# A hybrid decoder block on eight cores: the branch-gate tiles multiplied between the linear-key heads

## The chip, the cores and the metric

The kernel runs on the 8 cores of one Trainium2 chip. Each core computes 128 of the 1024 positions from its own copy of the inputs; nothing is exchanged. The metric is the time on the device, in microseconds, of the slowest core. A core has TensorE (matmuls; PE in the profile), VectorE (DVE), ScalarE (ACT), GpSimd (POOL), and queues that issue transfers, of which SyncE (SP) issues nearly all here.

## The reference

One decoder block, float32, D = 1024, 1024 positions:

```python
h = rmsnorm(x, norm1_g); proj = h @ w_in
aq, ak, av, gq, gk, gv, gr, glr, ga, gb = split(proj)
attn = dilated_attention_mixer(rope(aq), rope(ak), av)      # 3 groups of 4 heads
log_a = log_sigmoid(glr @ w_gate_lr + b_gate) / 16          # per head, per key channel
o = gla_chunked(gq, gk, gv, log_a)                          # 4 heads, keys 128, values 256
o = rmsnorm(o, gla_norm_g) * silu(gr)
mix = sigmoid(ga) * (attn @ w_branch_a) + sigmoid(gb) * (o @ w_branch_b)
x = x + mix @ w_out
g, u = split(rmsnorm(x, norm2_g) @ w_ffn_in)
x = x + (silu(g) * u) @ w_ffn_down
return rmsnorm(x, norm_f_g)
```

`ga` and `gb` are the branch gates, each 1024 wide. They are needed only where `mix` is formed, late in the kernel. `gr` is the output gate of the linear branch.

## The kernel before

**Precision and weight units.** Every large product is made of float32 data split in two: a high half (rounded to fp32r) and a low half (the rest). The weights come from DRAM as 170 units of 128 x 1024 floats (512 KB) in one fixed order, `PLAN`. A unit is loaded by SP into a slot (`raw`), rounded by ACT into `whi` (line 1048), and subtracted by DVE (line 1403) or by POOL (line 494) into `wlo`. Then TensorE multiplies high by high, high by low and low by high: three matmuls for each pair of 128 x 128 weights and columns. Which units POOL splits is the list `POOLED`; the others are DVE's. Each engine goes through its units in order, and only as far as the calls `round_until(n)` and `split_until(n)` in its own program say, between its other work. All programs are written out by hand; each engine takes its instructions in order.

**Slots.** A slot holds one unit. Until the values stage there are six; six more open when the decayed scores of all heads are split (`at_ready`), two more when the last gb unit is through. SP's load of a unit waits until the unit that had the slot has been multiplied.

**Order of the work.** (1) Queries, keys and values of the three attention groups, with softmax and combination. (2) The four linear-key heads, `gk0` to `gk3`: one unit each, all 1024 positions, 48 matmuls of 512 columns (`keys`, line 644), into two banks of the accumulator. In the middle of one, `gate_logits(h)` (line 801) makes the forget-gate logits of a later stage of the same or next head: in `gk1`, `gk2` and `gk3`, those of heads 1, 2 and 3, after the second of eight slabs. `decayed_scores(h)` (lines 844 to 857) follows a key later: scores of head 0 after gk1, of 1 after gk2, of 2 after gk3. (3) The gates of the core's own 128 positions: `gr0`, `gr1`, `ga0`, `ga1`, four units each (`own`, `token_unit`, lines 598 to 600), with the decayed scores of head 3 between the last two. (4) The values stage: eight times an X unit (`scores_times_x`, line 926) and a value unit (`times_values`, line 939); two units of gb0 or gb1 follow each of the value units 1 to 4. (5) The tail: branch products, mix, output product, feed-forward network, final norm.

**The chain of one linear head.** The logits of head h go to ACT (`soft_gate`: absolute value, relu, exp, ln, with table loads; lines 1204 to 1214), then to DVE (`log_decays`: a combination, two running sums, differences; lines 1590 to 1609), to POOL (`sum_chunks`, lines 520 to 533), to ACT (`decays_of_keys`, `decays_of_queries`: exponentials, lines 1223 to 1232), to DVE (`decay_keys`, `decay_queries`: the key's accumulator times the decays; lines 1619 to 1641) and to POOL (`level_keys`, lines 543 and 548). Then `decayed_scores(h)` can run, whose result DVE masks (`keep_causal`, line 1650), ACT rounds (`round_scores`, lines 1239 and 1243) and DVE splits (`split_scores`, lines 1656 and 1661). When the scores of all heads are split, the values stage can begin.

**Where these stand on POOL's queue.** Before: `split_until(FIRST["gk0"] + 2)` (gk1 and gk2), `level_keys(0)`, `sum_chunks(1)`, `split_until(LAST["gk3"])`, `level_keys(1)`, `sum_chunks(2)`, `level_keys(2)`, then the splits of two gr units around `sum_chunks(3)`, `level_keys(3)`, the rest.

## Time and profile before

| | |
|---|---|
| median of 2 runs | 493.25 us (491.81 to 494.70) |
| the profiled execution | 492.22 us |
| its span, slowest core | 489.7 us (cores: 483.1 to 489.7) |
| TensorE busy | 440.8 us, 90% |
| DVE busy | 347.0 us, 71% |
| ACT busy | 309.6 us, 63% |
| POOL busy | 146.5 us, 30% |
| DMA | 103.99 MB, mean 212 GB/s |

"Busy" is the time in which an engine works on an instruction; the span runs from the first instruction to the last. The end of a matmul is modelled, and matmuls overlap, so a high share of TensorE says that it had work, not that it ran at its best. The profile shows one execution, on its slowest core. A wait is put down to the event that came last, as far as the profile shows it.

### The profile page before, as it was taken

Reading aid. Unit: us, or ns where it says so; the run is one execution under the profiler, and the core shown is the slowest. Engines: PE = TensorE matmul, PEld = TensorE weight load, DVE = VectorE, ACT = ScalarE, POOL = GpSimd, SP = SyncE. Lnnn points to the kernel's source line nnn. Section 1 sums busy time; section 2 is a strip of 40 time slices with the busy share of each in tenths; the row PEclk is TensorE's granted clock in tenths of the full one; section 3 lists DMA queues with packets and bytes.
Section 4 is the critical chain, followed back from the end, with each engine's and each line's share of the span. In section 5 each row is a group of like instructions: output and inputs, shape, how many; then the busy total and the mean of one; then the engine's idle time right before and its main releaser. Section 6 shows DMA issues by size and latency. Waiting matters only on the chain.

```text
span 489.7 us, 5791 instructions; the slowest of 8 cores (483.1 to 489.7 us)
## 1 busy us (share of the span) xinstructions
PE 440.8 (90%) x2216; PEld 364.8 (74%) x2216; DVE 347.0 (71%) x389; ACT 309.6 (63%) x429; POOL 146.5 (30%) x115
## 2 busy tenths in 40 slices
PE   2979899799999999999976989999789799999993
PEld 2958787689887788888854878888566577777772
DVE  2568558960187285667699554673997999999985
ACT  3575469868623745676957554645837876586663
POOL 3000004504500025342374331240522544344340
PEclk9989999999999999998899899999999999999998
DMA  7986999746502111201185499998888889999911
GB/s 209 279 288 214 294 301 347 255 163 216 169 37 73 61 50 44 70 3 43 49 297 178 146 335 303 332 295 261 286 269 303 280 274 327 326 348 333 333 62 43
DMA packets 29402, 103.99 MB, mean 212 GB/s; under 512 B 3616, under 2 KB 3744, under 8 KB 29376
## 3 DMA queue, kind: packets, MB, share of 16 engines
q1 hardware_dynamic: 27504, 97.66, 60.9%
q10 hardware_dynamic: 1152, 4.19, 2.7%
q0 software_dynamic: 720, 1.77, 1.3%
q8 instruction: 17, 0.28, 0.3%
q14 instruction: 9, 0.07, 0.1%
HBM read 103.09 MB, written 0.52 MB: 212 GB/s over the span
## 4 chain that ended last, share of the span: by engine, by line
PE 49%; DVE 33%; DMA 8%; ACT 6%; issue 3%; SPq 0%; DVEq 0%; ACTq 0%
DVE wlo L1403 20%; PE ps L644 16%; DMA raw<-wstream 8%; PE ps L926 6%; ACT whi L1048 4%; PE ps L598 3%; PE ps L600 3%; PE ps L599 3%; PE ps L939 2%; PE ps L623 2%; PE ps L622 2%; PE ps L621 2%; PE ps L655 2%; DVE k L1444 1%; PE ps L847 1%
## 5 line engine op out<-in xcount | busy, mean ns | idle before, releaser
L1403 DVE TENSOR_TENSOR wlo<-raw,whi 128x1024 fp32r<-128x1024 f32 x135 | 210.1, 1589 | 53.7 <-ACT whi L1048 53.2
L1048 ACT ACTIVATE whi<-raw 128x1024 fp32r<-128x1024 f32 x170 | 169.5, 1054 | 40.1 <-DMA raw<-wstream 36.1
L494 POOL TENSOR_TENSOR wlo<-raw,whi 128x1024 fp32r<-128x1024 f32 x35 | 91.7, 2622 | 144.9 <-ACT whi L1048 144.9
L598 PE MATMUL ps<-wlo,h_hi 128*128 128x512 f32 x168 | 70.4, 419 | 20.2 <-DVE wlo L1403 16.8
L600 PE MATMUL ps<-whi,h_lo 128*128 128x512 f32 x168 | 67.3, 401 | 0.0
L599 PE MATMUL ps<-whi,h_hi 128*128 128x512 f32 x168 | 67.2, 400 | 0.0
L598 PEld LDWEIGHTS ps<-wlo,h_hi 128*128 128x128 f32 x168 | 32.8, 195 | 34.8 <-DVE wlo L1403 22.6
L459 POOL TENSOR_TENSOR ht_lo<-xt_raw,ht_hi 128x1024 fp32r<-128x1024 f32 x8 | 21.2, 2652 | 93.0 <-ACT ht_hi L1084 93.0
L600 PEld LDWEIGHTS ps<-whi,h_lo 128*128 128x128 f32 x168 | 32.5, 193 | 7.3
L599 PEld LDWEIGHTS ps<-whi,h_hi 128*128 128x128 f32 x168 | 32.8, 195 | 6.0
L644 PE MATMUL ps<-ht_lo,whi 128*128 128x512 f32 (+3 forms) x128 | 36.6, 367 | 0.0
L644 PE MATMUL ps<-ht_hi,whi 128*128 128x512 f32 (+3 forms) x128 | 35.9, 362 | 0.0
L644 PE MATMUL ps<-ht_hi,wlo 128*128 128x512 f32 (+3 forms) x128 | 35.6, 359 | 0.0
L644 PEld LDWEIGHTS ps<-ht_hi,whi 128*128 128x128 f32 x128 | 23.3, 192 | 3.4
L644 PEld LDWEIGHTS ps<-ht_hi,wlo 128*128 128x128 f32 x128 | 23.2, 191 | 3.4
L644 PEld LDWEIGHTS ps<-ht_lo,whi 128*128 128x128 f32 x128 | 22.5, 191 | 2.8
L926 PE MATMUL ps<-at_hi,wlo 128*128 128x512 f32 (+1 forms) x64 | 22.8, 356 | 0.0
L926 PE MATMUL ps<-at_hi,whi 128*128 128x512 f32 (+1 forms) x64 | 22.8, 356 | 0.0
L926 PE MATMUL ps<-at_lo,whi 128*128 128x512 f32 (+1 forms) x64 | 22.4, 350 | 0.0
L1364 ACT ACTIVATE silu_g<-ps,stats 128x256 f32<-128x256 f32 x11 | 5.2, 474 | 26.4 <-PE ps L600 26.4
L1015 PE MATMUL ps<-wlo,hid_hi 128*128 128x512 f32 x44 | 18.7, 424 | 2.3 <-DVE hid_lo L1793 0.9
L1017 PE MATMUL ps<-whi,hid_lo 128*128 128x512 f32 x44 | 17.3, 393 | 0.0
(268 smaller groups left out, 850.8 us busy)
## 6 DMA issues: line engine op xcount, KB each, us to landing
raw<-wstream SPq DMA_DIRECT2D x162, 512.0 KB, 6.3
xt_raw<-xt SPq DMA_DIRECT2D x8, 512.0 KB, 8.2
x_all<-xtok ACTq DMA_DIRECT2D x8, 512.0 KB, 4.7
raw<-xblk SPq DMA_DIRECT2D x8, 512.0 KB, 9.7
x_raw<-x3t SPq DMA_DIRECT2D x4, 256.0 KB, 8.7
x_sub<-xtok SPq DMA_DIRECT2D x2, 512.0 KB, 16.7
x<-xtok SPq DMA_DIRECT2D x1, 512.0 KB, 10.5
gain_sb<-gain SPq DMA_DIRECT2D x1, 512.0 KB, 11.6
```

Of the source, the lines that this page charges most:

```text
L459: pool.tensor_tensor(ht_lo[:, c, :], xt_raw[:, c, :], ht_hi[:, c, :].bitcast(F32), ALU.subtract)\
L494: pool.tensor_tensor(wlo[s][:, :], raw[s][:, :], whi[s][:, :].bitcast(F32), ALU.subtract)\
L598: pe.matmul(dst, x_hi[:, k, :], w_lo[:, kk, :], start=first, stop=False)
L599: pe.matmul(dst, x_hi[:, k, :], w_hi[:, kk, :], start=False, stop=False)
L600: mm = pe.matmul(dst, x_lo[:, k, :], w_hi[:, kk, :], start=False, stop=last)
L621: pe.matmul(bank(b), x_hi(k, t), w_lo[:, kk, :], start=(k == 0), stop=False)
L644: mm = pe.matmul(flat[:, at:at + m], a[:, kk, cols], x(k, at - h * width, m), start=at // HALF not in opened, stop=(k == KC - 1 and a is w ...
L926: mm = pe.matmul(dst[:, :, q:P], a[:, t, :], s[:, t, :, q:P], start=(t == 0 and s is at_lo), stop=(t == KC - 1 and a is x_lo), skip_group_ ...
L1015: pe.matmul(bank(4 + half), x_hi, w_lo[:, kk, :], start=first, stop=False)
L1017: mm = pe.matmul(bank(4 + half), x_lo, w_hi[:, kk, :], start=False, stop=last)
L1048: act.activation(whi[SLOT[u]][:, :], raw[SLOT[u]][:, :], ACT.Copy).then_inc(rounded, 1)
L1403: dve.tensor_tensor(wlo[s][:, :], raw[s][:, :], whi[s][:, :].bitcast(F32), ALU.subtract)\
```

## The change

The order of the units becomes: gk0, ga0, gk1, ga1, gk2, gb0, gk3, gb1, gr0, gr1, then X and value units with nothing between. So ga0 is multiplied between gk0 and gk1, ga1 after the decayed scores of head 0, gb0 after those of head 1, gb1 and gr0 after those of head 2, gr1 after those of head 3. The 24 gate units thus all stand ahead of the values stage, where before it was 16.

ACT copies each gate's raw sums, times the row's norm factor, into the free halves of the regions at 64 and 72 KB (`raw_a`, `raw_b`), and makes both sigmoids of 1024 columns when the fourth copy is done. Gate logits 2 and 3 are made after the fourth slab of the key and no longer after the second, since they share banks with a gate whose copy they wait for. Of the late slots two (36 and 44 KB) open after gk3, four when head 3's scores are split, two when the sigmoids are made. The list `POOLED` takes the four keys but gk0, and every fourth unit of a gate, from gk1 on. The programs of ACT, DVE and POOL are written in the new order; the diff, cut to its core:

```diff
@@ plan and slots
-WITH_VALUES = {c: [(f"gb{(c - 1) // 2}", (c - 1) % 2 * 2 + j) for j in range(2)] for c in range(1, 5)}
-    for h in range(HEADS):
+    for h, gate in enumerate(("ga0", "ga1", "gb0", "gb1")):
         add(f"gk{h}", 1)
-    for name in ("gr0", "gr1", "ga0", "ga1"):
+        add(gate, 4)
+    for name in ("gr0", "gr1"):
         add(name, 4)
...
-        plan.extend(WITH_VALUES.get(c, ()))
...
+        if n == FREED_BY_KEYS:
+            free.update({s: LAST["gk3"] for s in KEYS_SLOTS})
         if n == LATE:
-            free.update({s: LATE - 1 for s in range(EARLY_SLOTS, LATE_SLOTS)})
-        if n == LATEST:
-            free.update({s: LATEST - 1 for s in range(LATE_SLOTS, LAST_SLOTS)})
+            free.update({s: FIRST["gr1"] - 1 for s in SCORES_SLOTS})
+            free.update({s: LAST["gr1"] for s in GATES_SLOTS})
...
 POOLED = [n for n in range(FIRST["gk1"], UNITS)
-          if n <= LAST["gk3"] or n in (FIRST["gr1"], LAST["gr1"], FIRST["ga0"])
-          or n > LAST["gr1"] and n % 4 == 3]
+          if PLAN[n][0][:2] == "gk" or n < LATE and PLAN[n][1] == 3 or n > LATE and n % 4 == 3]
@@ SP
-                if EARLY_SLOTS <= SLOT[n] < LATE_SLOTS and USE[n] == 1:
+                if SLOT[n] in SCORES_SLOTS and USE[n] == 1:
                     sp.wait_ge(at_done, HEADS)
                     sp.wait_ge(at_ready, 2 * HEADS)
+                if SLOT[n] in GATES_SLOTS and USE[n] == 1:
+                    sp.wait_ge(gates_ready, 2)
...
-                if n == LAST["ga0"]:
+                if n == FIRST["gr1"]:
                     sp.wait_ge(multiplied, LAST["gk3"] + 1)
                     sp.dma_start(gla_gain[:, :], glagain_in.to_broadcast([P, GV])).then_inc(gla_gain_loaded, 16)
@@ POOL
             sum_chunks(0)
-            split_until(FIRST["gk0"] + 2)
+            split_until(FIRST["gk1"])
             level_keys(0)
...
             sum_chunks(1)
-            split_until(LAST["gk3"])
+            split_until(LAST["ga1"])
             level_keys(1)
+            split_until(FIRST["gk2"])
             sum_chunks(2)
+            split_until(LAST["gb0"])
             level_keys(2)
-            split_until(LAST["gr0"])
-            split_until(FIRST["gr1"])
+            split_until(FIRST["gk3"])
             sum_chunks(3)
-            split_until(FIRST["ga0"])
+            split_until(LAST["gb1"])
             level_keys(3)
-            split_until(LAST["ga1"])
+            split_until(LAST["gr1"])
@@ TensorE
+            def logits_after_gate(h):
+                pe.wait_ge(gates_copied, h)
+                gate_logits(h)
+
+            own("ga0", 6)
             gla_keys(1, {1: logits_after_keys, 5: turn_attention})
+            pe.wait_ge(gates_copied, 1)
             decayed_scores(0)
+            pe.wait_ge(z_read, 2)
+            own("ga1", 0)
 
             pe.wait_ge(attn_split, 1)
-            gla_keys(2, {1: lambda: gate_logits(2)})
+            gla_keys(2, {3: lambda: logits_after_gate(2)})
             decayed_scores(1)
+            pe.wait_ge(z_read, 3)
+            own("gb0", 1)
 
             pe.wait_ge(gk_read, 2)
-            gla_keys(3, {1: lambda: gate_logits(3)})
+            gla_keys(3, {3: lambda: logits_after_gate(3)})
             decayed_scores(2)
             pe.wait_ge(z_read, HEADS)
-            own("gr0", 0)
-            own("gr1", 1)
-
-            pe.wait_ge(gk_read, 3)
-            own("ga0", 2)
+            own("gb1", 0)
+            own("gr0", 1)
             decayed_scores(3)
-            own("ga1", 3)
+            pe.wait_ge(gates_copied, 4)
+            own("gr1", 0)
...
-                for name, j in WITH_VALUES.get(c, ()):
-                    if j == 0:
-                        pe.wait_ge(gate_r_ready, int(name[2]) + 1)
-                    token_unit(name, j, bank(int(name[2])), h3_hi[:, :, P:SUB], h3_lo[:, :, P:SUB])
@@ ACT, from head 2 on (ga0 and ga1 are copied in the same way under heads 0 and 1)
+            def copy_gate(name, b, kept):
+                group_done(act, name)
+                act.activation(kept, bank(b).rearrange("p (c q) -> p c q", c=4), ACT.Copy, scale=rstd_own)\
+                    .then_inc(gates_copied, 1)
...
+            round_until(FIRST["gk3"])
             decays_of_keys(2)
             decays_of_queries(2)
-            round_until(FIRST["gk2"] + GLA_AHEAD)
+            round_scores(1)
+            round_until(FIRST["gk3"] + 1)
+            copy_gate("gb0", 1, raw_b[:, 0:4, :])
+            round_until(FIRST["gk3"] + 3)
             soft_gate(3)
-            round_until(FIRST["gr1"] + 1)
-            round_scores(2)
-            round_until(LAST["gr1"])
+            round_until(FIRST["gr0"])
             decays_of_keys(3)
             decays_of_queries(3)
-            round_until(FIRST["ga0"])
+            round_scores(2)
+            round_until(FIRST["gr0"] + 2)
+            copy_gate("gb1", 0, raw_b[:, 4:8, :])
+            round_until(LAST["gr0"] + 1)
+            act.wait_ge(gates_copied, 4)
+            branch_gate(sig_a, raw_a)
+            branch_gate(sig_b, raw_b)
+            round_until(FIRST["gr1"] + 2)
...
+            output_gate(0, 1)
+            round_until(LAST["gr1"])
             round_scores(3)
-            branch_gate("ga", 1, 3, sig_a, gate_a_ready)
+            round_until(LAST["gr1"] + 2)
+            output_gate(1, 0)
@@ DVE, heads 0 and 1 first, then from head 2 on
+            split_until(LAST["ga0"])
             dve.wait_ge(gq_ready, 1)
             decay_keys(0)
...
+            split_until(LAST["ga1"])
             decay_keys(1)
...
+            split_until(LAST["gb0"])
+            decay_keys(2)
             keep_causal(1)
+            decay_queries(2)
             split_scores(1)
...
+            split_until(FIRST["gk3"] + 2)
+            log_decays(3)
+            split_until(FIRST["gr0"])
+            decay_keys(3)
             keep_causal(2)
-            log_decays(3)
+            decay_queries(3)
+            split_scores(2)
             split_until(FIRST["gr1"] + 2)
-            split_scores(2)
-            decay_keys(3)
-            decay_queries(3)
-            ahead("gr0")
-            ahead("gr1")
-            split_until(LAST["ga1"])
             keep_causal(3)
             split_scores(3)
```

## Rows read from the trace of the kernel before

**Rows 1.** Windows: us, busy us (instructions) per engine, PEclk, DMA share, GB/s.

```profile
192.67:241.00 48.33, 48.33 (x253) 40.99 (x252) 32.74 (x63) 33.63 (x53) 14.17 (x27) 0.96 0.13 41
241.00:279.10 38.10, 30.21 (x129) 23.50 (x128) 32.45 (x43) 24.23 (x41) 21.44 (x18) 0.91 0.56 183
279.10:340.80 61.70, 60.09 (x338) 53.08 (x337) 33.65 (x27) 33.31 (x38) 14.97 (x6) 1.00 0.93 307
340.80:489.70 148.90, 129.43 (x562) 99.06 (x561) 134.69 (x113) 99.40 (x136) 57.30 (x21) 0.99 0.80 265
...
245.00:265.00 20.00, 12.24 (x49) 8.53 (x48) 19.82 (x28) 13.81 (x18) 14.38 (x15) 1.00 0.71 241
```

**Rows 2.** TensorE's timeline: start, us, operation, count, idle before it and releaser.

```profile
255.01 0.50 PE L598 MATMUL ps<-wlo,h_hi 128*128 128x512 f32 x1 [1.66 <-POOL wlo L494]
```

**Rows 3.** Chain of waits, 175 to 242 us: start, us, what.

```profile
192.67 2.74 PE ps L644 x12
...
195.86 5.45 PE ps L644 x24
...
204.51 0.89 PE ps L844 x8
...
208.00 0.47 PE ps L857 x4
...
223.85 4.39 PE ps L644 x12
```

**Rows 4.** Chain of waits in the values stage, one X and one value unit.

```profile
309.21 4.57 PE ps L926 x24
313.79 1.48 PE ps L939 x12
```

**Rows 5.** Timeline of ACT, around the decays of head 1, and one table load.

```profile
200.53 1.15 ACT L1212 ACTIVATE soft<-soft,stats 128x1024 f32<-128x1024 f32 x1
...
208.91 0.23 ACT L1223 ACTIVATE vecs<-stats 128x32 f32<-128x32 f32 x1 [5.23 <-POOL stats L533]
...
209.57 1.04 ACT L1225 ACTIVATE k_end<-soft 128x1024 f32<-128x1024 f32 x1
...
264.95 1.28 ACT L1300 ACT_TABLE_LOAD   x1
```

**Rows 6.** Timeline of DVE: head 1, then head 3's log_a and two splits.

```profile
201.79 1.23 DVE L1590 SCALAR_TENSOR_TENSOR log_a<-log_a,soft 128x1024 f32<-128x1024 f32 x1 [4.16 <-ACT soft L1212]
203.14 2.34 DVE L1598 TENSOR_TENSOR_SCAN b_cum<-restart,log_a 128x512 f32<-128x512 f32 x2
...
206.28 1.22 DVE L1609 TENSOR_TENSOR soft<-b_cum 128x1024 f32<-128x1024 f32 x1
...
210.72 1.22 DVE L1619 TENSOR_TENSOR k_end<-ps,k_end 128x1024 f32<-128x1024 f32 x1 [2.62 <-ACT k_end L1225]
...
213.06 1.64 DVE L1403 TENSOR_TENSOR wlo<-raw,whi 128x1024 fp32r<-128x1024 f32 x1
...
217.34 1.13 DVE L1661 SCALAR_TENSOR_TENSOR at_lo<-at_own,stats,at_hi 128x128 fp32r<-128x128 f32 x4
...
241.51 3.15 DVE L1590 SCALAR_TENSOR_TENSOR log_a<-log_a,soft 128x1024 f32<-128x1024 f32 x1
...
249.07 2.35 DVE L1403 TENSOR_TENSOR wlo<-raw,whi 128x1024 fp32r<-128x1024 f32 x2
```

**Rows 7.** Timeline of POOL: level_keys(1), and the split beside log_a.

```profile
213.58 1.74 POOL L548 TENSOR_TENSOR k_l<-k_end,vecs 128x128 f32<-128x128 f32 x2
...
241.20 2.38 POOL L494 TENSOR_TENSOR wlo<-raw,whi 128x1024 fp32r<-128x1024 f32 x1 [5.72 <-ACT whi L1048]
```

**Rows 8.** The page, parts 5 and 6: groups (busy us, mean ns, idle), DMA.

```profile
L1048 ACT ACTIVATE whi<-raw 128x1024 fp32r<-128x1024 f32 x170 | 169.5, 1054 | 40.1 <-DMA raw<-wstream 36.1
...
L494 POOL TENSOR_TENSOR wlo<-raw,whi 128x1024 fp32r<-128x1024 f32 x35 | 91.7, 2622 | 144.9 <-ACT whi L1048 144.9
...
raw<-wstream SPq DMA_DIRECT2D x162, 512.0 KB, 6.3
```

More of the change, by code:

```diff
@@ L63 @@
 EARLY_SLOTS = 6
-LATE_SLOTS = 12
+KEYS_SLOTS = (6, 7)
+SCORES_SLOTS = (8, 9, 10, 11)
+GATES_SLOTS = (12, 13)
 LAST_SLOTS = 14
@@ L115 @@
 WV_UNIT = {part: n for n, (name, part) in enumerate(PLAN) if name == "wv"}
+FREED_BY_KEYS = FIRST["gb1"]
 LATE = FIRST["x"]
-LATEST = LAST["gb1"] + 1
 def slot_plan():
@@ L202, in block_program @@
         h3_lo = sb("h3_lo", 72, [P, KC, SUB], F32R)
-        slot_kb = [80 + 8 * s for s in range(EARLY_SLOTS)] + [160, 168, 176, 36, 44, 196, 64, 72]
+        slot_kb = [80 + 8 * s for s in range(EARLY_SLOTS)] + [36, 44, 160, 168, 176, 196, 64, 72]
         raw = [sb(f"raw{s}", kb, [P, UNIT]) for s, kb in enumerate(slot_kb)]
@@ L1263, in _ @@
             decays_of_queries(0)
-            round_until(FIRST["gk0"] + GLA_AHEAD)
+            def copy_gate(name, b, kept):
+                group_done(act, name)
+                act.activation(kept, bank(b).rearrange("p (c q) -> p c q", c=4), ACT.Copy, scale=rstd_own)\
+                    .then_inc(gates_copied, 1)
+            round_until(FIRST["gk1"] + 1)
+            copy_gate("ga0", 6, raw_a[:, 0:4, :])
+            round_until(FIRST["gk1"] + 3)
             round_gate(2)
@@ L1269, in _ @@
                 .then_inc(attn_rounded, 1)
+            round_until(FIRST["gk2"])
             decays_of_keys(1)
-            round_until(FIRST["gk1"] + GLA_AHEAD)
             decays_of_queries(1)
             round_scores(0)
+            round_until(FIRST["gk2"] + 1)
+            copy_gate("ga1", 0, raw_a[:, 4:8, :])
+            round_until(FIRST["gk2"] + 3)
             round_gate(3)
             soft_gate(2)
-            round_scores(1)
+            round_until(FIRST["gk3"])
             decays_of_keys(2)
@@ L1288, in output_gate, with branch_gate @@
-            def output_gate(n):
-                ahead(f"gr{n}")
+            round_scores(2)
+            round_until(FIRST["gr0"] + 2)
+            copy_gate("gb1", 0, raw_b[:, 4:8, :])
+            round_until(LAST["gr0"] + 1)
+            def branch_gate(dst, kept):
+                act.activation(dst[:, :].rearrange("p (c q) -> p c q", c=KC), kept, ACT.Sigmoid).then_inc(gates_ready, 1)
+            act.wait_ge(gates_copied, 4)
+            branch_gate(sig_a, raw_a)
+            branch_gate(sig_b, raw_b)
@@ L1290, in output_gate @@
+            round_until(FIRST["gr1"] + 2)
+            def output_gate(n, b):
                 group_done(act, f"gr{n}")
-                act.activation(silu_r[:, 2 * n:2 * n + 2, :], bank(n).rearrange("p (h v) -> p h v", h=2), ACT.Silu,
+                act.activation(silu_r[:, 2 * n:2 * n + 2, :], bank(b).rearrange("p (h v) -> p h v", h=2), ACT.Silu,
                                scale=rstd_own).then_inc(gate_r_ready, 1)
-            output_gate(0)
-            output_gate(1)
-            def branch_gate(name, n, b, dst, signal):
-                ahead(f"{name}{n}")
-                group_done(act, f"{name}{n}")
-                act.activation(dst[:, n * HALF:(n + 1) * HALF], bank(b), ACT.Sigmoid, scale=rstd_own).then_inc(signal, 1)
@@ L1312, in _ @@
                                scale=gain1[:, c:c + 1]).then_inc(ah_rounded, 1)
-                for n in range(2):
-                    if c == 2 * n + 4:
-                        branch_gate("gb", n, n, sig_b, gate_b_ready)
             root_table(1)
@@ L1673, in _ @@
             combine_near()
-            split_until(FIRST["gk0"] + GLA_AHEAD)
+            split_until(FIRST["gk1"] + 2)
             split_gate(2)
@@ L1679, in _ @@
                               attn_hi[:, :, :].bitcast(F32), ALU.subtract).then_inc(attn_split, 1)
+            split_until(LAST["ga1"])
             decay_keys(1)
-            split_until(FIRST["gk1"] + GLA_AHEAD)
             dve.wait_ge(gla_mask_loaded, 16)
@@ L1685, in _ @@
             split_scores(0)
+            split_until(FIRST["gk2"] + 2)
             split_gate(3)
             log_decays(2)
+            split_until(LAST["gb0"])
+            decay_keys(2)
             keep_causal(1)
+            decay_queries(2)
             split_scores(1)
[L1690 to L1692 removed]
+            split_until(FIRST["gk3"] + 2)
+            log_decays(3)
+            split_until(FIRST["gr0"])
+            decay_keys(3)
             keep_causal(2)
[L1694 removed]
+            decay_queries(3)
+            split_scores(2)
             split_until(FIRST["gr1"] + 2)
[L1696 to L1701 removed]
             keep_causal(3)
```

21 lines of the change are left out of this document (8 added, 13 removed).

## The prediction

> **What bounds the kernel now.** I read the page first, then the span in four stretches, then the chain of waits, then the queues of the three other engines around the linear-key heads. The profiled execution took 492.22 us with a span of 489.7 us; the median of the two runs is 493.25 us, so a sum made against the profile lies 1.0 us under the median. About 2%, 9.9 us, is what a measurement of this kernel can tell from no change.
>
> The four stretches [rows 1] start at 192.67 us, where the second linear key (gk1) begins. From there to 241.0 TensorE never waits, and the DMA engines are busy 13% of the time: six slots hold the weights, and they turn over only as fast as keys are used up. From 241.0 to 279.1, where gr0, gr1, ga0 and ga1 are multiplied, TensorE is busy 30.2 of 38.1 us: holes of the kind in [rows 2], where it waits for the low half of a weight unit. From 279.1 to 340.8, the values stage (eight X units, eight value units, and eight units of gb0 and gb1 in between), it is busy 60.1 of 61.7. The tail of 148.9 us has DVE busy 134.7 and TensorE 129.4. Hence a transfer saved gains nothing by itself: the question is when the values stage starts, and how long it is.
>
> **The pieces.** Four units of one gate are 24 matmuls of 512 columns, 5.45 us at full clock [rows 3]; one unit is 1.36. A key head is 48 of them: gk1 takes 11.85 us with its gate logits and the turning of the attention, gk2 and gk3 11.35 without the turning. The decayed scores of a head take 3.96 us (204.51 to 208.47) [rows 3]. The values stage repeats 4.57 + 1.48 us for an X unit and a value unit [rows 4], and 2.72 us more where two gate units stand behind them.
>
> **What the change removes.** The values stage loses 8 gate units on TensorE, where it is almost without holes: 4 x 2.72 = 10.9 us, leaving 61.7 - 10.9 = 50.8. ACT and DVE lose roundings and splits there, which were hidden under TensorE (both are busy 33 of 61.7 us) and gain nothing.
>
> **What it moves in.** From 192.67 to the first X unit TensorE now has 24 gate units, not 16: 6 x 5.45 = 32.7; the three keys 34.6; four decayed scores 15.8. Sum 83.1 us of work at full clock. Before, it was 72.2 in 86.4 us. Without holes the values stage would start at 275.8, 3.3 us earlier than now. So all turns on the holes.
>
> **The hole before each key.** The weight unit of a key is split on POOL. In the kernel before, POOL splits gk3 at its leisure, ahead of `level_keys(1)`. In the new order `split_until(FIRST["gk2"])` stands behind `level_keys(1)`, and that of gk3 behind `level_keys(2)`, on a queue that goes in order. `level_keys(h)` needs the end of the whole chain that starts with the logits of head h. That chain can be read for head 1. Logits done at 195.86 [rows 3]; the softplus on ACT ends at 201.68, the two scans on DVE at 205.48, POOL's sums release ACT at 208.91, ACT's decays end at 210.61, and DVE's decay of the key and POOL's `level_keys` at 215.32 [rows 5 to 7]. That is 19.5 us; 2.4 to 2.6 us of splitting on POOL follow [rows 8], so 22.1 us from a head's logits to the start of the next key.
>
> TensorE goes as follows. ga0 to 198.1 (its units are loaded behind v0 as the keys were before, and DVE splits them by 190.8; the key decays of head 0 wait some 2.5 us for that, with 17 us to spare). gk1 starts at 198.1, its logits are done at 201.3, it ends at 210.0; decayed scores 0 to 213.9; ga1 to 219.4. gk2 may start at 201.3 + 22.1 = 223.4: **a hole of 4.0**. The logits of head 2 now stand after the fourth slab and not the second, so they are done 5.45 + 0.45 later, at 229.3; gk3 may start at 251.4, while TensorE is through with gk2, scores 1 and gb0 at 244.2: **a hole of 7.2**.
>
> **The holes behind the last key.** Logits of head 3 done at 257.3; key and decayed scores 2 done at 266.7. gb1's third unit is split by DVE (1.2 us: 249.07 [rows 6]) only behind the whole of `log_decays(3)`, 11.6 us after the logits (head 1's ended at 207.5 [rows 6]), its fourth by POOL behind the sums (13.0) plus 2.4: 272.7, where TensorE wants it at 270.8: 1.9 in all. gr0's first unit is ready, the second stands on DVE behind decays of keys and queries, causal mask and score split of head 3 and 2. That series took 210.72 to 218.47 with one split of 1.64 in it, so 6.1 us [rows 6]; it starts 14.9 us after the logits, at 272.2, and with a split of 1.2 the unit is there at 279.6, against 275.5: 4.1. Then gr0 to 283.7, decayed scores 3 to 287.6, gr1. ACT meanwhile has its serial row: four roundings, a copy, a table load and two sigmoids (1.28 [rows 5] and, as wide as a rounding, 2 x 1.1), two roundings, another load and the first silu, one rounding; it is done near 290, POOL's split near 292.6. After scores 3 the clock fell before (below), 1.6 us, so gr1 ends at 294.7 whichever of the two is late. DVE's score split and that of X unit 0 end about then too. 192.67 + 83.1 + 4.0 + 7.2 + 1.9 + 4.1 + 1.6 = 294.6.
>
> **Edits that I cost at nothing.** The four copies of raw sums (0.6 each on ACT, an estimate: half as wide as a rounding of 1.05 [rows 8]) and the roundings beside them lie in ACT's waits, such as the 5.23 us for POOL's sums [rows 5]; without that cover each would push the chain by its length. SP issues gk2 behind four ga1 loads, when ga0's last unit is through at 198.1; landing takes 6.3 us in the median [rows 8], so it is there by 205, 14 us early. The gain of the linear heads is issued at gr1, whose wait (gk3 done) is long met. The late slots open when head 3's scores are split, about 293, and the first X, second X and first value unit are in freed early slots already, as before. The new bank 6 for ga0 costs no wait.
>
> **Two unknown prices.** (1) DVE and POOL collide. `log_a` took 3.15 us where its siblings took 1.23: it began at 241.51, inside a POOL split that lasted until 243.58 [rows 6, 7]. The Trainium skill (SBUF — State Buffer, on the shared port pair) says that a DVE operation with two SBUF inputs and a GpSimd operation exclude each other for a whole instruction. This trace agrees: 243.58 + 1.1 is where `log_a` ended. The new order puts a POOL split and a DVE split side by side behind the sums of heads 1 and 2, just ahead of the decayed keys. Price 0 (DVE wins or has slack: the decayed key waits for ACT anyway) to 1.9 each; I take 1.0 in all. The low bound is 1 below nothing: `level_keys(1)` itself, with 1.74 us for its two products of 128 columns [rows 7], may have lost time to a collision that the new order spares it.
>
> (2) The clock. Twelve matmuls that take 2.74 took 4.39 at 223.85, right after decayed scores [rows 3]; mean clock was 0.96 and 0.91 in the two stretches [rows 1]. The two levels are 1.2 and 2.4 GHz. One fall costs 1.65. After scores 0 there was none, after 1, 2 and 3 there was. In the new order falls after scores 0 to 2 are covered by the holes behind them; that after scores 3 is in the sum. Holes of 1.7 us between gr and ga units cost no clock (1.00 from 245 to 265 [rows 1]); holes of 4 to 7 us are not in this trace. Bounds: none of them, or 1.65 for each of four, 6.6. I take none, by the nearest rows. The Trainium skill (TensorE: Matmul & The Clock Gate, What's actually happening) says that an idle array falls to half clock and must be busy again to regain it; by that rule the key holes each cost a fall, which is a rival below.
>
> **Sum.** The values stage starts at 294.6 + 1.1 = 295.7 and not 279.1: +16.6. It is shorter by 10.9. The tail is left as it is: its units keep their numbers, their split between DVE and POOL and 14 slots. Net +5.7 us: 492.2 + 5.7 = **498 us**, 1% over the median. Its own range is 493 to 503.
>
> **Rivals.**
> - *The keys are not held.* If POOL's queue or the chain is faster than I read, both key holes (11.2) go and the rest moves with them: 498 - 11.2 = 487. Against it: the order is in the text and head 1's chain is measured. Chance 0.11.
> - *No holes at all*, the gates filling TensorE wholly: 275.8 + 1.6 = 277.4, thus -1.7 - 10.9 = -12.6, and 480 us, faster by over 2%. For it: TensorE had no hole from 192.67 to 241. Against: it then had no gate unit whose split stood behind a head's chain. Chance 0.10.
> - *Slower: the clock falls in the holes.* Place: the restart of gk2, gk3, gb1 and gr0; the first two lie ahead of a head's logits and so lengthen the chain. Price 1.65 each, 6.6 in all: 504.6. From four falls, or three with a POOL collision beside them (498 + 4.95 + 1), it is over 503.1, the 2% line. For it: 0.91 where holes and scores alternate. Against: the short holes kept the clock. Chance 0.20.
> - The forecast has 0.59. That the change does not do what it says has no room: every unit is still multiplied once.
>
> Faster by over 2%: 0.11 (the second rival and a little of the first). Slower by over 2%: 0.20. Within: 0.69. The range goes from just under the first rival, 485, to the clock rival with its collisions, 507.
>
> **What would show it.** Right: TensorE waits 3 to 5 us for POOL's split before gk2 and 6 to 9 before gk3, and POOL's wait before that is for the decayed key; a third group of waits for DVE in gr0; the first X matmul at 293 to 299; values stage 50 to 52 us long; the tail 148 to 150. Wrong: no wait before gk3, or a first X matmul before 285; a values stage that stays near 60 because a load or ACT takes TensorE's place; a clock below 0.9 from 192 to 290, which is the third rival; a tail shorter by more than 2 us, for which I have no term.

## The result, and the profile after

The changed kernel takes **507.16 us** (median of 11 runs), the kernel before, run beside it on the same chip, 491.72 us (median of 10). The ratio is **1.0297, 95% interval 1.027 to 1.0325**: slower, and by more than the 2% that can be told from no change. I had forecast 498 us, 485 to 507. Each ratio leaves out the executions in which a die ran at a lower clock, while the medians of the runs contain them; this matters most for the last experiment.

The profiled execution took 506.1 us, with a span of 504.1 us on its slowest core, core 6. From the page, TensorE's busy time, the granted clock in forty slices and a group of the keys' matmuls:

```profile
PE 449.6 (89%) x2216; PEld 371.6 (74%) x2216; DVE 348.8 (69%) x391; ACT 311.7 (62%) x431; POOL 143.3 (28%) x113
...
PEclk9989999999999999988879879999999999999998
...
L650 PE MATMUL ps<-ht_lo,whi 128*128 128x512 f32 (+3 forms) x128 | 37.7, 377 | 8.0 <-POOL wlo L499 8.0
```

Nothing was added to TensorE's work, yet its busy time went from 440.8 to 449.6 us. The clock line is below 9 in six slices between about 214 and 302 us; in the same line of the kernel before it is so in three there:

```profile
PEclk9989999999999999998899899999999999999998
```

The last row above has TensorE idle 8.0 us ahead of the key matmuls, put down to POOL's split.

The stretches of core 6, as windows (us, then busy us and instructions of PE, PEld, DVE, ACT and POOL, granted clock, DMA share, GB/s). The first is the heads and gates, up to the first X matmul at 305.65; six pieces of it follow, those in which the clock was at half speed for a time; then the values stage and the tail.

```profile
194.68:305.65 110.97, 95.95 (x426) 77.76 (x426) 70.74 (x116) 67.77 (x103) 38.97 (x49) 0.88 0.38 126
225.65:234.50 8.85, 8.85 (x29) 7.14 (x30) 4.70 (x14) 1.95 (x4) 0.00 (x0) 0.73 0.06 22
240.00:248.00 8.00, 8.00 (x42) 6.73 (x41) 6.68 (x8) 3.30 (x4) 3.98 (x9) 0.79 0.36 96
256.00:265.00 9.00, 8.92 (x29) 7.20 (x30) 4.78 (x14) 2.04 (x3) 0.00 (x0) 0.71 0.01 2
281.00:287.00 6.00, 4.58 (x12) 3.34 (x12) 5.74 (x16) 4.46 (x13) 2.42 (x4) 0.72 0.55 194
289.00:295.00 6.00, 6.00 (x23) 4.92 (x23) 5.10 (x3) 5.97 (x7) 3.19 (x1) 0.76 0.29 109
298.00:305.65 7.65, 7.65 (x30) 6.22 (x30) 5.28 (x11) 4.32 (x11) 2.38 (x1) 0.78 0.20 71
305.65:355.50 49.85, 49.25 (x290) 44.10 (x289) 27.91 (x21) 24.14 (x28) 12.94 (x5) 1.00 0.85 279
355.50:504.10 148.60, 129.93 (x562) 99.06 (x561) 134.09 (x113) 99.44 (x136) 58.12 (x21) 0.99 0.80 265
```

The same work that was counted as 83.1 us at full clock kept TensorE busy 95.95 us, so I put 12.85 us down to half clock; 110.97 - 95.95 = 15.0 us are holes. The same reckoning has to be made for the kernel before: its first two rows in [rows 1] have TensorE busy 48.33 + 30.21 = 78.54 us for work counted as 72.2, so 6.3 us of half clock were there already, beside 7.9 us of holes. (Both counts of work may be a little low, by about 1 us: an estimate, from the busy time that lies under a granted clock of one half, which explains 5.1 of the 6.3 and 11.6 of the 12.85.) The values stage and the tail answer to the third and fourth row of [rows 1]: 61.7 became 49.85, 148.9 became 148.6.

TensorE's waits from 194.68 on (us in total, times, the longest):

```profile
PE ps L650 <- POOL wlo L499: 8.0, 2, 4.0
PE ps L604 <- POOL wlo L499: 4.0, 2, 2.8
PE ps L604 <- DVE wlo L1425: 3.0, 2, 2.7
```

The chain of waits (start, us, what) shows what each of the two key holes did next:

```profile
202.85 0.47 PE ps L807 x2
...
225.65 7.98 PE ps L650 x24
233.62 0.47 PE ps L807 x2
...
256.08 8.10 PE ps L650 x24
264.18 0.47 PE ps L807 x2
```

L807 are the gate logits of heads 1, 2 and 3. From the end of one to the start of the next key are 22.3 us (203.32 to 225.65) and 22.0 us (234.09 to 256.08). Then come 24 matmuls, which take 5.45 us elsewhere [rows 3], in 7.98 and 8.10 us, and they stand ahead of the next logits. The eight cores agree: the two holes are 2.6 to 4.0 and 3.2 to 4.0 us, and from a key's first matmul to the logits behind its twenty-fourth are 6.9 to 8.5 us.

The timelines of TensorE, POOL and DVE where the first hole ends (idle time and its releaser in brackets):

```profile
225.65 0.77 PE L650 MATMUL ps<-ht_lo,whi 128*128 128x512 f32 x1 [3.98 <-POOL wlo L499]
...
223.11 2.40 POOL L499 TENSOR_TENSOR wlo<-raw,whi 128x1024 fp32r<-128x1024 f32 x1
...
223.33 2.33 DVE L1655 TENSOR_TENSOR q_l<-q_beg,vecs 128x128 f32<-128x128 f32 x1
```

The hole is 3.98 us. DVE's `q_l`, a product of 128 columns, takes 2.33 us beside POOL's split; head 3's, with no split beside it, takes 0.29.

Since a single core wanders by a few us ahead of this stretch, the experiments are compared by medians over the eight cores. "Heads and gates" runs from the first matmul behind gk0 and the attention (gk1 before, ga0 after) to the first X matmul.

| us, medians of 8 cores | heads and gates | of it TensorE busy | of it holes | values stage | tail |
|---|---|---|---|---|---|
| before | 86.4 | 78.5 | 7.8 | 60.2 | 148.9 |
| after | 110.5 | 95.9 | 14.8 | 49.8 | 148.9 |
| e1, keys split first | 100.3 | 90.9 | 9.1 | 49.8 | 148.9 |
| e2, holes filled | 106.3 | 97.5 | 8.9 | 49.8 | 148.9 |
| e3, logits early | 104.1 | 93.6 | 10.5 | 49.8 | 148.9 |
| e4, before with keys held | 106.1 | 80.9 | 25.1 | 60.8 | 148.9 |
| e5, e1 and e3 | 98.5 | 88.9 | 9.7 | 49.8 | 148.9 |
| e6, e5 and gates released | 96.9 | 90.6 | 6.1 | 49.8 | 149.0 |
| e7, head 3's tail alone | 107.3 | 93.7 | 13.9 | 49.7 | 148.9 |
| e8, e6 with scores between gates | 93.7 | 89.1 | 4.5 | 50.0 | 149.0 |

The change costs 24.1 us in the heads and gives back 10.4 in the values stage. Of the 24.1, 10.9 are the work that moved in (83.1 - 72.2), some 6.5 more half clock and 7.0 more holes. The medians of the columns need not add up to the last tenth; e2's busy time has about 7.7 us of added matmuls in it.

### The profile page after: what moved, and what is told of

It reads as the page before. It is cut to its first block, busy times and chain, and to the rows that moved or that the text cites. A ratio compares the mean times of both kernels' runs of the same rounds, so it can differ in the third digit from the quotient of the medians.

```text
span 504.1 us, 5794 instructions; the slowest of 8 cores (495.9 to 504.1 us)
## 1 busy us (share of the span) xinstructions
PE 449.6 (89%) x2216; PEld 371.6 (74%) x2216; DVE 348.8 (69%) x391; ACT 311.7 (62%) x431; POOL 143.3 (28%) x113
## 4 chain that ended last, share of the span: by engine, by line
PE 44%; DVE 29%; ACT 9%; DMA 8%; issue 4%; POOL 4%; SPq 0%; DVEq 0%; ACTq 0%; POOLq 0%
DVE wlo L1425 18%; PE ps L650 11%; DMA raw<-wstream 8%; PE ps L939 5%; PE ps L604 4%; ACT whi L1057 4%; PE ps L605 3%; PE ps L606 3%; PE ps L627 3%; PE ps L628 3%; PE ps L629 3%; PE ps L952 2%; POOL wlo L499 2%; PE ps L661 2%; DVE b_cum L1620 1%
## 5 line engine op out<-in xcount | busy, mean ns | idle before, releaser
L499 POOL TENSOR_TENSOR wlo<-raw,whi 128x1024 fp32r<-128x1024 f32 x33 | 88.9, 2693 | 130.8 <-ACT whi L1057 130.8
L604 PE MATMUL ps<-wlo,h_hi 128*128 128x512 f32 x168 | 72.1, 429 | 17.3 <-DVE wlo L1425 13.2
L605 PE MATMUL ps<-whi,h_hi 128*128 128x512 f32 x168 | 69.4, 413 | 0.0
L606 PE MATMUL ps<-whi,h_lo 128*128 128x512 f32 x168 | 68.9, 410 | 0.0
L464 POOL TENSOR_TENSOR ht_lo<-xt_raw,ht_hi 128x1024 fp32r<-128x1024 f32 x8 | 20.0, 2501 | 96.6 <-ACT ht_hi L1093 96.6
L650 PE MATMUL ps<-ht_lo,whi 128*128 128x512 f32 (+3 forms) x128 | 37.7, 377 | 8.0 <-POOL wlo L499 8.0
L606 PEld LDWEIGHTS ps<-whi,h_lo 128*128 128x128 f32 x168 | 33.8, 201 | 7.8
L1336 ACT ACTIVATE ah_hi<-ps,vecs 128x512 fp32r<-128x512 f32 x8 | 5.5, 688 | 21.1 <-PE ps L939 21.0
```

Of the source, the lines that this page charges most:

```text
L464: pool.tensor_tensor(ht_lo[:, c, :], xt_raw[:, c, :], ht_hi[:, c, :].bitcast(F32), ALU.subtract)\
L499: pool.tensor_tensor(wlo[s][:, :], raw[s][:, :], whi[s][:, :].bitcast(F32), ALU.subtract)\
L604: pe.matmul(dst, x_hi[:, k, :], w_lo[:, kk, :], start=first, stop=False)
L605: pe.matmul(dst, x_hi[:, k, :], w_hi[:, kk, :], start=False, stop=False)
L606: mm = pe.matmul(dst, x_lo[:, k, :], w_hi[:, kk, :], start=False, stop=last)
L650: mm = pe.matmul(flat[:, at:at + m], a[:, kk, cols], x(k, at - h * width, m), start=at // HALF not in opened, stop=(k == KC - 1 and a is w ...
```

## The experiments

The theory formed on the trace above: the two keys are held by POOL's order, and each hole costs its own length and a fall of the clock ahead of the next logits. The rivals: something else sets the end, so that freeing the keys only moves the wait; or the clock falls whether TensorE is idle in the holes or not. Each expectation gives the numbers of both sides.

**e1: POOL splits each key ahead of `level_keys`.**

```diff
             split_until(LAST["ga1"])
-            level_keys(1)
             split_until(FIRST["gk2"])
+            level_keys(1)
             sum_chunks(2)
             split_until(LAST["gb0"])
-            level_keys(2)
             split_until(FIRST["gk3"])
+            level_keys(2)
```

> The changed kernel with one thing moved: POOL splits gk2 ahead of level_keys(1) and gk3 ahead of level_keys(2). Theory A (POOL's order holds the keys, and each long hole costs clock besides): the waits for POOL before gk2 and gk3 fall from 4.0 us each to about 1, the first 24 matmuls of each of the two keys take 5.5 us and not 8.0 and 8.1; logits of head 2 come 6 us earlier, those of head 3 11 to 12 us earlier, and the time is 507.2 - 11.5 = about 496. Theory B (TensorE would have waited there anyway, for the chain of the head or for loads; POOL's order only names the wait): another releaser takes its place, 505 to 508. Theory C (the clock falls because of the decayed scores and the queue of gates, not because of holes): the waits shrink but the slow matmuls stay, about 501.

Measured: 496.76 us against 493.37, ratio 1.0065 (1.003 to 1.0099). Core 2, waits and chain:

```profile
PE ps L604 <- POOL wlo L499: 4.7, 2, 2.8
PE ps L650 <- POOL wlo L499: 0.6, 1, 0.6
```

```profile
220.81 5.44 PE ps L650 x24
...
245.48 8.37 PE ps L650 x24
```

The keys now wait 0.6 us on this core and 0.8 to 1.6 on the others, and not 8.0. Both keys run at full clock (5.4 to 5.6 us to the logits) on seven cores; on core 2 gk3 is still at half clock, behind shorter holes in gb0. Two pairs of lines swapped in POOL's program are worth 10.2 us in the heads, half of it holes and half busy time. Expected were about 496 us by theory A and 505 or more by theory B, so the theory holds for the order of the queue, and the wait did not merely move.

**e2: the holes stay, but TensorE isn't idle in them.** Matmuls of data that is already there, into banks that are free, ahead of gk2 and gk3; their results are not used.

```diff
+            def keep_busy(b, count):
+                for i in range(count):
+                    pe.matmul(bank(b), h3_hi[:, 0, P:SUB], ht_hi[:, 0, 0:HALF], start=True, stop=True)
...
+            keep_busy(1, 18)
             gla_keys(2, {3: lambda: logits_after_gate(2)})
...
+            keep_busy(0, 16)
             gla_keys(3, {3: lambda: logits_after_gate(3)})
```

> The changed kernel with extra matmuls of 512 columns into a free bank, whose result nobody reads: 18 ahead of gk2 and 16 ahead of gk3, 4.1 and 3.6 us at full clock, so about as long as the two waits for POOL. The waits for the split stay as they are; only TensorE is busy in them. Theory A (it is the hole that costs the clock): the first 24 matmuls of gk2 and gk3 take about 5.5 us and not 8.0 and 8.1, logits of head 3 come 5.1 us earlier, and the time is about 502. Theory C (the clock falls for what ran before, the decayed scores): nothing gained, 507 or more, as the extra matmuls can only delay.

Measured: 502.65 us, ratio 1.0162 (1.0088 to 1.0236). The chain of core 0, L907 being the added matmuls:

```profile
222.96 4.08 PE ps L907 x18
227.04 5.60 PE ps L650 x24
...
251.66 4.67 PE ps L907 x16
256.34 5.44 PE ps L650 x24
```

Both keys start no earlier than their units allow, but run in 5.60 and 5.44 us, and on all eight cores in 5.4 to 5.6 (to the logits), where the changed kernel took 6.9 to 8.5. More work made the kernel faster than the changed one by 4.2 us in the heads. This shows that the half clock behind the two holes came from TensorE's idleness in them, and what it cost apart from the wait itself. On cores 0, 1 and 6 the clock fell while the added matmuls ran ahead of gk3, behind a wait of 1.8 us in gb0 (here 4.67 us for 16), and there it cost the keys nothing. The Trainium skill (TensorE: Matmul & The Clock Gate, What's actually happening) says that half clock is what an idle array goes to and that activity releases it; the two rows agree.

**e3: logits 2 and 3 after the second slab**, as in the kernel before.

```diff
-            gla_keys(2, {3: lambda: logits_after_gate(2)})
+            gla_keys(2, {1: lambda: logits_after_gate(2)})
...
-            gla_keys(3, {3: lambda: logits_after_gate(3)})
+            gla_keys(3, {1: lambda: logits_after_gate(3)})
```

> The changed kernel with the gate logits of heads 2 and 3 back after the second slab of the key, where the kernel before had them. Theory A (each key waits for a chain that starts at the logits of the head before, so anything ahead of the logits is on the path): 2.73 us at full clock for each of two heads; the second twelve matmuls may run at full or at half clock already, so 5.4 us to 7 us in all, the time 500 to 502. Theory B (the chain is not what holds the keys): no change within 1 us, 507.

Measured: 499.95 us, ratio 1.0123 (1.0065 to 1.0181). Core 2's chain:

```profile
224.36 5.46 PE ps L650 x12
229.82 0.66 PE ps L807 x2
...
252.47 5.27 PE ps L650 x12
```

From the logits' end (230.48) to gk3 are 22.0 us once more, which is the chain of the prediction for the third time. But the twelve matmuls ahead of the logits take 5.46 us, where they take 2.74 at full clock [rows 3]: the whole slow piece lies ahead of the logits either way. From gk2's start to the end of its logits are 6.1 us and not 8.4, so 2.3 us per head are won, not 5.45. The two holes before the keys stay (7.9 us on this core); on most cores that before gk3 is 2.7 to 2.8 us and not 4.0. The heads gain 6.4 us, 4.3 of them in holes. Theory A had 500 to 502 us; 499.95 is at its edge, and far from the 507 of theory B.

**e4: the kernel before, with its keys held by the same order of POOL**, the gates left where they were.

```diff
             sum_chunks(1)
-            split_until(LAST["gk3"])
             level_keys(1)
+            split_until(FIRST["gk2"])
             sum_chunks(2)
             level_keys(2)
+            split_until(FIRST["gk3"])
```

The split of gk2, which stood ahead of `level_keys(0)`, is moved here too.

> The kernel before the change with only POOL's order made as in the changed one: gk2 split behind level_keys(1), gk3 behind level_keys(2). No gate is moved. Theory A: there is no gate work to stand in the hole, so gk2 waits until about 217.8 us and not 208.5 (9.3 us), gk3 another 9 to 10 us, and each hole costs 1.7 to 2.6 us of clock; of that about 2 us are given back since gr0's units are then ready: 491.7 + 20 = about 510, between 506 and 516. Theory B (the order of POOL's queue costs nothing by itself): 492 to 494.

Measured: 514.69 us, ratio 1.0405 (1.0329 to 1.0482). Core 2, the wait and the chain:

```profile
PE ps L645 <- POOL wlo L494: 19.6, 2, 10.2
```

```profile
214.41 2.41 POOL wlo L494
216.95 5.22 PE ps L645 x12
```

The fault is put into the kernel before, and its heads go from 86.4 to 106.1 us: 19.6 of wait, and twelve matmuls in 5.22 us and not 2.74. Its 514.69 us lie in the 506 to 516 expected, and theory B had 492 to 494. The holes before the keys are 19.6 us here and 8.0 in the changed kernel, so the gates between the heads did cover more than half of what POOL's order costs; the change brought both the order and the cover.

**e5: e1 and e3 together.**

> The keys split first on POOL, as in e1, and the logits of heads 2 and 3 after the second slab, as in e3. If the holes of the keys are what both edits work on, their gains overlap but for the hole before gk3 that e1 left (0.6, behind a hole of 1.8 in gb0): the chain then starts 2.7 us earlier for each of the two heads, and the fourth units of gb0 and gb1 come 2.7 us earlier each: 496.8 - 3 to 5 = 492 to 494, level with the kernel before. If the two gains were independent (10 and 6 us) it would be 490 or less; if e1's gain was all of it, 497.

Measured: 494.20 us against 493.03, ratio 1.0043 (1.0019 to 1.0067). The heads take 98.5 us. What waits is now the rest, on core 3:

```profile
PE ps L604 <- DVE wlo L1425: 4.2, 1, 4.2
PE ps L604 <- POOL wlo L499: 2.6, 2, 1.7
PE ps L650 <- POOL wlo L499: 1.5, 2, 0.8
PE ps L807 <- ACT raw_b L1277: 1.0, 1, 1.0
PE ps L807 <- ACT raw_a L1277: 1.0, 1, 1.0
```

The two fixes are worth 10.2 and 6.4 us alone and 12.0 together: they share the clock's falls and the chain. That is what was expected, 492 to 494 us, if the two gains overlap. New are the last two lines: with the logits early, TensorE waits for the copies of the raw sums, which I had costed at nothing.

**e6: e5, and the gate units released too.** The gates' fourth units go from POOL to DVE, and gr0's last two to POOL; ACT rounds gr0 before head 3's decays, and the sigmoids move into the values stage. The core of the edit:

```diff
 POOLED = [n for n in range(FIRST["gk1"], UNITS)
-          if PLAN[n][0][:2] == "gk" or n < LATE and PLAN[n][1] == 3 or n > LATE and n % 4 == 3]
+          if PLAN[n][0][:2] == "gk" or PLAN[n] in (("gr0", 2), ("gr0", 3), ("gr1", 3)) or n > LATE and n % 4 == 3]
...
             soft_gate(3)
-            round_until(FIRST["gr0"])
+            round_until(LAST["gr0"])
             decays_of_keys(3)
...
-            branch_gate(sig_a, raw_a)
-            branch_gate(sig_b, raw_b)
```

> As e5, and the fourth units of ga0 to gb1 are split by DVE and not by POOL, gr0's units are rounded ahead of head 3's decays and its last two split on POOL, its second on DVE ahead of the decayed key; ACT copies ga1, gb0 and gb1 as soon as the scores of the head are rounded, and makes the sigmoids within the values stage. Theory A: no unit of a gate stands any more behind the chain of a head, so TensorE has no hole over 1 us from gk1 to the first X unit; 83.1 us of work and three or four falls of the clock after decayed scores (1.65 each) give a values stage that starts 88 to 90 us after ga0 and not 111, thus 492 - 9 = about 483, or a ratio of 0.98 to the kernel before (0.975 to 0.985). Theory B (something else, transfers or ACT, takes the place of the holes): over 490.

Measured: 493.78 us against 493.03, ratio 1.0005 (0.9967 to 1.0043). **A miss:** I expected 0.975 to 0.985. Core 2, the stretch and three pieces of it as windows, and TensorE's waits:

```profile
195.60:291.10 95.50, 90.67 (x427) 75.06 (x426) 67.61 (x118) 64.34 (x100) 38.15 (x47) 0.93 0.43 144
...
235.00:240.00 5.00, 5.00 (x36) 4.54 (x35) 4.83 (x7) 3.03 (x4) 1.49 (x3) 0.91 0.34 105
240.00:245.00 5.00, 5.00 (x18) 3.95 (x18) 2.73 (x3) 1.15 (x3) 4.76 (x8) 0.75 0.39 126
...
280.00:285.00 5.00, 5.00 (x23) 4.60 (x23) 3.08 (x4) 1.88 (x4) 3.34 (x1) 0.50 0.15 58
```

```profile
PE ps L848 <- DVE at_lo L1674: 2.2, 1, 2.2
PE ps L805 <- ACT raw_b L1275: 1.4, 1, 1.4
PE ps L805 <- ACT raw_a L1275: 1.2, 1, 1.2
```

Two things went wrong. Holes of 4.8 us are left on this core and 6.1 in the median, where none over 1 us was expected: the releasers named are now DVE's split of the scores and ACT's copies, as theory B had it (over 490 us). And TensorE is busy 90.67 us and not 83.1: 7.6 us of half clock are left, where three or four falls of 1.65, 5.0 to 6.6 us, were expected. Against e5 the holes shrank by 3.6 us and the busy time grew by 1.7. From 235 to 245 there is no hole at all. There the clock falls behind 4 us of matmuls of 16 to 128 columns, the decayed scores of head 1 (234.99 to 238.9). So holes are not the only thing that precedes a fall; [rows 3] have the same, 4.39 for 2.74 us. Nor does every core do the same: head 1's scores are followed by a fall on three of the eight cores here (1, 2 and 4). I had read those rows and given them a price only behind head 3. This case then had one open question: are those falls to be avoided, or part of the price of this stretch?

**e7: only head 3's end of it, on the changed kernel** (ACT and DVE make gr0's first units ready before head 3's decays; as in e6, DVE also waits for the split of head 2's scores before it masks head 3's).

```diff
             soft_gate(3)
-            round_until(FIRST["gr0"])
+            round_until(FIRST["gr0"] + 2)
...
             log_decays(3)
-            split_until(FIRST["gr0"])
+            split_until(FIRST["gr0"] + 2)
             decay_keys(3)
```

> The changed kernel, keys held as in it, but ACT rounds gr0's second and third unit ahead of head 3's decays, and DVE splits them ahead of the decayed key of head 3. Theory A: the wait of 2.7 us for DVE in gr0 goes, with the fall of the clock behind it (about 1.4 us): 507.2 - 4 = about 503. Rival: the decayed scores of head 3 come later by what stands ahead of them and take it back: 506 to 508.

Measured: 503.51 us, ratio 1.023 (1.0204 to 1.0255), heads 107.3. About 503 was expected. No wait for DVE is left in the heads of the slowest core, that for POOL in the gates is 5.7 us and not 4.0; the wait for DVE in gr0, the term of 4.1 in my sum, was worth 3.2 us net.

**e8: e6, with the scores cut up.** The decayed scores of heads 0, 1 and 2 are put in three parts between the four units of the gate that follows them, and ACT copies the finished gate between the two halves of `round_scores`.

```diff
+            def own_and_scores(name, b, h):
+                parts = scores_parts(h) + (lambda: None,)
+                for j in range(4):
+                    token_unit(name, j, bank(b), h3_hi[:, :, P:SUB], h3_lo[:, :, P:SUB])
+                    parts[j]()
...
-            decayed_scores(1)
...
-            own("gb0", 1)
+            own_and_scores("gb0", 1, 1)
...
-            round_scores(1)
-            copy_gate("gb0", 1, raw_b[:, 0:4, :])
+            round_scores(1, lambda: copy_gate("gb0", 1, raw_b[:, 0:4, :]))
```

> The sixth experiment's kernel with one more edit: the decayed scores of heads 0, 1 and 2, which there run as one stretch of small matmuls, are cut in three parts and put between the four units of ga1, gb0 and gb1, and ScalarE copies the finished gate between the two halves of the scores' rounding. In the sixth kernel the heads and gates took 96.9 us: 83.1 of matmuls, 4.8 of waits and some 7.6 to 9 of half clock, of which the clock fell right behind the decayed scores of heads 1, 2 and 3. Theory: the clock falls because of the unbroken stretch of small matmuls; cut up, the falls behind heads 1 and 2 go (1.6 to 2 us each) and the logits wait less for ScalarE's copies (2.6 us there). Heads and gates then take about 92 us, the time is about 489 us, 0.985 to 0.995 of the kernel before. Rival: the falls do not come from the stretch of small matmuls but from the waits before the logits, or what is saved is given back where the scores end later and the rounding and the key chain behind them with it: the heads and gates stay at 96 to 98 us and the time at or over 493 us, 0.999 to 1.004 of before.

Measured: ratio **0.9943 (0.99 to 0.9987)**, the medians of all executions being 496.50 and 494.36 us. Windows of core 2, and the timeline around two of its waits:

```profile
193.30:285.30 92.00, 87.77 (x426) 73.48 (x426) 67.24 (x118) 63.71 (x99) 38.74 (x47) 0.94 0.45 149
...
235.00:245.00 10.00, 7.57 (x44) 6.13 (x43) 7.03 (x10) 4.17 (x11) 7.64 (x11) 1.00 0.56 181
...
265.00:275.00 10.00, 10.00 (x37) 8.28 (x36) 7.45 (x17) 6.53 (x16) 7.81 (x8) 0.69 0.48 178
```

```profile
238.82 0.50 PE L602 MATMUL ps<-wlo,h_hi 128*128 128x512 f32 x1 [1.74 <-DVE wlo L1431]
...
262.51 0.80 PE L602 MATMUL ps<-wlo,h_hi 128*128 128x512 f32 x1 [1.80 <-DVE wlo L1431]
```

The same wait on core 0, and the window behind it:

```profile
240.33 0.50 PE L602 MATMUL ps<-wlo,h_hi 128*128 128x512 f32 x1 [1.73 <-DVE wlo L1431]
...
240.00:248.10 8.10, 7.77 (x24) 6.47 (x25) 5.17 (x8) 4.70 (x13) 6.32 (x10) 0.58 0.22 83
```

On core 2 the clock stays at 1.00 from 205 to 255, through the scores of heads 0 and 1 and a wait of 1.74 us; one fall is left, around a wait of 1.80 us for a split on DVE behind the second part of head 2's scores. But only cores 2 and 3 do so. On the other six the clock falls in gb0, around the wait behind the second part of head 1's scores (0.58 on core 0). Counted over the eight cores, the scores of heads 0, 1 and 2 have a fall in or right behind them 0, 6 and 4 times in e8, and 3, 3 and 3 times in e6. So the falls behind heads 1 and 2 did not go, though the theory said they would; new waits of 1.7 to 1.8 us for DVE's splits now stand there, and no run parts the small matmuls from these waits. What the edit gained, 3.2 us in the heads, is by the medians 1.7 in holes and 1.5 in busy time (on core 2 alone 0.6 and 2.9). The heads take 92.0 to 94.9 us on the eight cores, between what the theory (92) and its rival (96) said. The ratio lies inside the 0.985 to 0.995 expected, at its upper end, with an interval that reaches past it: the number came out, by a mechanism that is not shown. This version is faster than the changed kernel, and than the kernel before by a little over half a percent.

## Why the prediction was wrong

Point by point, against core 6 of the changed kernel.

- **The hole before gk2: right.** 4.0 predicted, 3.98 measured, released by POOL's split. The chain of 22.1 us from logits to the next key measured 22.3 and 22.0, and 22.0 in e3. e1 and e4 show from both sides that it is POOL's order that makes the hole.
- **The hole before gk3: place right, size off.** 7.2 predicted, 4.0 measured. The chain from logits to key held (22.0), but the work under it took longer: the clock fell behind head 1's scores (0.79 from 240 to 248 us), which costs gb0 about 1.7 us, and gb0's late fourth unit, split by POOL behind head 2's sums, which I had left out, added a hole of 1.2. Both lie under the chain and cost nothing by themselves; here the prediction's word that such a fall is covered was right.
- **The holes in gb1 and gr0: right in kind.** Predicted 1.9 in gb1, for DVE and POOL, and 4.1 for DVE in gr0; measured 2.8 for POOL and 0.4 for DVE in gb1, and 2.7 in gr0. On cores 1 and 4 it is 1.9 and 4.2.
- **The clock: the step that failed.** Under "Two unknown prices" I took no fall in the long holes, by the row of 245 to 265 us in [rows 1], where holes of 1.7 us cost none, and the sum has one fall alone, 1.6 us behind scores 3. Measured are 12.85 us of half clock. Two things were wrong in it. The price: behind a hole of 4 us the next 24 matmuls took 2.5 and 2.65 us longer, not 1.65, the figure of a fall behind scores. The place: both stand ahead of logits, on the chain. The nearest row was the wrong one to take; holes of 4 us differ from those of 1.7 in just the thing that was asked, and the row was of core 0 alone. Core 2 of the same execution of the kernel before is at half clock behind such short holes:

```profile
254.76 0.47 PE L598 MATMUL ps<-wlo,h_hi 128*128 128x512 f32 x1 [1.89 <-POOL wlo L494]
...
256.00:262.00 6.00, 4.24 (x9) 2.37 (x9) 5.96 (x8) 4.22 (x6) 3.09 (x3) 0.50 0.66 202
```

In the same way "after scores 0 there was none, after 1, 2 and 3 there was" is core 0's; over the eight cores of that trace it is 3, 6, 7 and 7. The rule of the clock gate, named in the prediction, gave the better answer for the long holes, and e2 shows it: with the holes filled, 4.2 us come back. A check was left out as well: [rows 1] have 78.54 us of busy time for 72.2 of work, 6.3 us where the sum for the new order has 1.6. A part of that lies under the holes, as the prediction argued and the fall in gb0 shows, so it can't simply be added; but it says that half clock in this stretch was no small term even before.

- **The collision of DVE and POOL: right in kind.** It fell on `q_l` (2.33 us for 0.29), behind the decayed key and off the path; a price in the sum (1.0 in the text, 1.1 in the addition) can't be read from the trace.
- **Edits costed at nothing.** The copies of raw sums did no harm in the changed kernel; in e5 and e6, once the keys were early, the logits waited 2.0 and 2.6 us for them. "Hidden" held only under the cover of the longer wait.
- **Values stage and tail: right.** 50.8 predicted, 49.85 measured; the tail of 148.9 moved by 0.3.

The sum with what it measured: 498 + 11.25 (clock: 12.85 against 1.6) - 3.3 (holes and collisions: 15.0 against 18.3) - 1.25 (values stage and tail) = 504.7; core 6 came to the heads 2.0 us later (194.68 and not 192.67), 0.5 less lies around the span, which makes 506.2 for a profiled execution of 506.1, and the median is 1.1 above it. It is the third rival, the clock falling in the holes, chance 0.20, at 504.6, that came true, in its four places; beside them the clock fell in gb0 and, as the sum had it, in gr1. The rival asked too little per fall ahead of the keys.

Shown by experiment are the cost of POOL's order (e1, e4) and the half clock behind the two long holes (e2). Open is the rest of the clock, the larger part of the 12.85 us: why the same stretch is followed by a fall on one core and not on another. In e8 two edits, the scores cut up and ACT's copy moved, went together, and no run parts them. That a fall behind the scores needs no hole is shown by e6 and [rows 3]; what makes it come or not, these runs do not show. On core 2 of e8 a wait of 1.74 us kept the clock and one of 1.80 did not, behind the same kinds of matmuls; and a wait of 1.73 in the same place did not keep it on core 0.

## What to carry to other kernels

When a unit's preparation is put behind a step of the same chain on an in-order queue, count the whole chain as the distance between two units, and ask first whether two lines of that queue can be swapped: here that was worth 10 us of 24. Before adding up work at full clock, hold the same sum for the kernel before against its busy time: here it fell short by 6.3 us, and such a shortfall is either a term of its own or has to be shown to lie under a wait. Read the clock on every core, since one core's row for it is one draw. Give every new hole on TensorE that is longer than any in the trace a second price, the slow matmuls behind it, and put it on the chain if the next producer stands behind them. And when work is moved in to fill a stage, look at what feeds it: the gates did fill TensorE, but their own splits stood behind the same sums.

## What the runs showed of the hardware

- Behind a hole of 4.0 us, 24 matmuls of 512 columns took 7.98 and 8.10 us in place of 5.45; with added matmuls in the hole they took 5.60 and 5.44 (e2), and the eight cores agree. Useless work was worth 4.2 us.
- The clock also fell with TensorE never idle, behind 4 us of matmuls of 16 to 128 columns (e6, 239 us; 4.39 for 2.74 us in [rows 3]), but not each time: in the kernel before on 3, 6, 7 and 7 of the eight cores behind the scores of heads 0 to 3. Where they stood between matmuls of 512 (e8), it kept to 1.00 through heads 0 and 1 on two cores and fell in head 1's on six.
- Short holes are no safe ground either: 0.50 behind holes of 1.2 and 1.9 us on core 2 of the kernel before, 1.00 from 245 to 265 us on its core 0 [rows 1].
- POOL's small sums suffer beside a DVE split as DVE does beside POOL's. One of seven columns, 0.18 us elsewhere (changed kernel, core 6, 215.38 us), in e6:

```profile
265.85 1.19 POOL L531 COPY stats<-b_cum 128x7 f32<-128x7 f32 x1
```

DVE's four splits began at 264.64 there. The Trainium skill (SBUF — State Buffer, SBUF: two separate sides) says that a DVE operation with two SBUF inputs and a GpSimd operation that reads SBUF exclude each other for a whole instruction; this row agrees, one operation of POOL for each split of DVE's. It may be a part of why e6 gained less than I expected: head 3's sums, on the path, took 7.1 us there, and in the changed kernel 5.3 for the same head and 4.3 for head 1.
